# Expert up projection read and multiplied in halves of 896 columns instead of blocks of 256

**Profile.** How to read it: one execution, slowest core, us unless ns; L and a number is a source line. 1 busy time by engine, 2 the same in 40 slices (tenths; PEclk the granted TensorE clock), 3 DMA queues, 4 the chain that set the end, 5 groups by cost and what they waited for, 6 DMA issues and landing times.

```text
span 2030.0 us, 31329 instructions
## 1 busy us (share of the span) xinstructions
PE 1919.4 (95%) x11802; PEld 1664.5 (82%) x11802; DVE 1193.3 (59%) x1739; ACT 907.2 (45%) x1218; POOL 58.8 (3%) x79
## 2 busy tenths in 40 slices
PE   8898998999998999999989988899799999999997
PEld 5798667788886887678869766899799999999996
DVE  1654864444444333224446666466568889888987
ACT  2523662222223332112233454233467777777773
POOL 0000210000000000000000021000000000000000
PEclk8899997999998999999989889799799999999998
DMA  8333440123232433533234443255289999999994
GB/s 271 97 107 101 143 134 15 54 92 104 90 97 62 124 98 114 157 87 94 66 109 139 125 159 123 64 177 175 88 274 326 325 333 349 313 323 325 354 317 177
DMA packets 300942, 339.23 MB, mean 167 GB/s; under 512 B 13456, under 2 KB 274984, under 8 KB 300848
## 3 DMA queue, kind: packets, MB, share of 16 engines
q1 hardware_dynamic: 287520, 295.17, 45.6%
q0 software_dynamic: 11552, 42.47, 6.5%
q10 hardware_dynamic: 1776, 0.27, 0.1%
HBM read 336.83 MB, written 1.05 MB: 166 GB/s over the span
## 4 chain that ended last, share of the span: by engine, by line
PE 89%; DVE 6%; ACT 3%; DMA 1%; issue 1%; SPq 0%; DVEq 0%; POOL 0%; POOLq 0%; ACTq 0%
PE psA L571 64%; PE psB L571 22%; DMA half_raw<-w_mod 1%; PE psA L669 1%; DVE half_lo L1420 1%; PE psA L713 1%; ACT whi L1139 1%; DVE wlo L1420 1%; PE psA L1013 1%; DVE hf L1528 1%; DVE tmp L1420 0%; ACT headsT L1139 0%; ACT L1139 0%; DVE brlo L1420 0%; DVE hlo L1541 0%
## 5 line engine op out<-in xcount | busy, mean ns | idle before, releaser
L1420 DVE TENSOR_TENSOR wlo<-raw,whi 128x1024 fp32r<-128x1024 f32 x212 | 250.2, 1222 | 523.5 <-ACT whi L1139 523.2
L1139 ACT ACTIVATE whi<-raw 128x1024 fp32r<-128x1024 f32 x212 | 212.8, 1051 | 613.5 <-PE psA L571 562.9
L1420 DVE TENSOR_TENSOR elo<-eraw,ehi 128x1024 fp32r<-128x1024 f32 x336 | 398.3, 1222 | 77.4 <-ACT ehi L1139 76.0
L1139 ACT ACTIVATE ehi<-eraw 128x1024 fp32r<-128x1024 f32 x336 | 341.7, 1054 | 107.3 <-PE psB L571 65.6
L571 PE MATMUL psA<-hhi,whi 128*128 128x512 f32 (+1 forms) x864 | 313.3, 363 | 8.8 <-DVE hlo L1541 3.4
L571 PE MATMUL psA<-hlo,whi 128*128 128x512 f32 (+1 forms) x864 | 312.4, 362 | 0.0
L571 PE MATMUL psA<-hhi,wlo 128*128 128x512 f32 (+1 forms) x864 | 312.2, 361 | 0.0
L571 PE MATMUL psA<-ehi,ghi 128*128 128x256 f32 x896 | 257.7, 288 | 0.4 <-ACT glo L1139 0.4
L571 PE MATMUL psA<-ehi,glo 128*128 128x256 f32 x896 | 254.2, 284 | 0.0
L571 PE MATMUL psA<-elo,ghi 128*128 128x256 f32 x896 | 254.2, 284 | 0.0
L571 PEld LDWEIGHTS psA<-hhi,whi 128*128 128x128 f32 x864 | 166.2, 192 | 34.3 <-issue 3.7
(11 more groups left out here) (240 smaller groups left out, 3091.2 us busy)
## 6 DMA issues: line engine op xcount, KB each, us to landing
eraw<-moe_w SPq DMA_DIRECT2D x336, 512.0 KB, 5.3
raw<-w_in SPq DMA_DIRECT2D x104, 512.0 KB, 4.6
half_raw<-w_mod POOLq DMA_DIRECT2D x64, 512.0 KB, 4.2
raw<-ffn_w SPq DMA_DIRECT2D x60, 512.0 KB, 4.1
modring<-w_mod SPq DMA_DIRECT2D x8, 1024.0 KB, 12.0
raw<-w_branch SPq DMA_DIRECT2D x16, 512.0 KB, 4.4
raw<-w_out SPq DMA_DIRECT2D x16, 512.0 KB, 4.1
modfull<-w_mod POOLq DMA_DIRECT2D x8, 1024.0 KB, 7.8
```

Source lines behind the costliest of these rows:

```text
L1139: return nc.scalar.activation(out, in_, func, **k)
L1420: return V.tensor_tensor(out, a, b, op)
```

**Timings so far.**

| what | value |
|---|---|
| three timed executions | 2023.88, 2028.16, 2033.20 us (median 2028.16) |
| profiled execution, span | 2030.0 us |
| TensorE busy | 1919.4 us, 95% |
| VectorE busy | 1193.3 us, 59% |
| ScalarE busy | 907.2 us, 45% |
| chain that ended last | TensorE 89%, VectorE 6%, ScalarE 3%, DMA 1% |
| expert weight transfers | 336 of 512 KB, first issued at 1439.6 us, last at 1998.4 us |
| a transfer, issue to landing (median) | 5.3 us |

**Computes.**

```python
def swiglu(h, w1, w3, w2):
    return (jax.nn.silu(h @ w1) * (h @ w3)) @ w2
...
def moe_swiglu(h, router_w, router_b, w1, w3, w2):
    logits = (h @ router_w + router_b).astype(jnp.float32)
    top_v, top_i = lax.top_k(logits, TOP_K)
    p = jax.nn.softmax(top_v, axis=-1)
    combine = jnp.sum(jax.nn.one_hot(top_i, N_EXPERTS, dtype=jnp.float32) * p[..., None], axis=-2)
    out = combine[..., 0:1].astype(h.dtype) * swiglu(h, w1[0], w3[0], w2[0])
    for e in range(1, N_EXPERTS):
        out = out + combine[..., e:e + 1].astype(h.dtype) * swiglu(h, w1[e], w3[e], w2[e])
    return out
```

**Patch.** The up projection is cut in two halves of 896 columns. A unit is now two k-chunks (256 rows) of w1 or w3 by 896 columns: four units of w1, four of w3, then the same for the second half, so 16 up units of 896 KB, two transfers each, with rows of 3.5 KB. Each k-chunk is six matmuls: three of 512 and three of 384 columns, into two banks of psA for w1 and two for w3. Silu, the product, the seven transposes and the split come once in each half, on 896 columns. The last two chunks of w2 are units of their own, of half the size, so that an expert has 24 units in place of 21. The raw ring has four buffers, the rings of high and low parts stay at three. A few semaphores of the routing are merged, and the slot weights (cw) go to another column of psA.

```diff
-UPS = DFE // UC
-DOWNS = EXP_CHUNKS // 2
-GU = 2 * UPS + DOWNS
...
+UPN = DFE // 2
+UPB = UPN - 512
+UPC = UPN // P
+UPQ = 4
+UPU = 4 * UPQ
+DOWN_ROWS = tuple((2 * j, 2 * j + 2) for j in range(6)) + ((12, 13), (13, 14))
+GU = UPU + len(DOWN_ROWS)
 
...
 RING = 3
-assert GU % RING == 0 and UNIT == 2 * D
+RAW_RING = 4
+assert GU % RING == 0 and GU % RAW_RING == 0 and UNIT == 2 * D
+
+
+def half_size(u):
+
+    return UPN if u < UPU else (DOWN_ROWS[u - UPU][1] - DOWN_ROWS[u - UPU][0]) * D // 2
+
+
+def half_of(u, h):
+
+    return slice(h * half_size(u), (h + 1) * half_size(u))
...
-        eraw = at("eraw", [P, 3, UNIT], F32, base)
+        eraw = [at(f"eraw{s}", [P, UNIT], F32, x) for s, x in enumerate((base, base + 4 * UNIT, base + 8 * UNIT, region + 24 * UNIT))]
         ehi = at("ehi", [P, 3, UNIT], F32R, base + 12 * UNIT)
...
-        eup = at("eup", [P, 2, UC], F32, hregion + 8 * DFE + 8 * D)
...
+        eup = at("eup", [P, UPN], F32, hregion + 8 * DFE + 8 * D)
...
-                        name = "moe_w2" if u >= 2 * UPS else ("moe_w1", "moe_w3")[u % 2]
+                        up = u < UPU
+                        name = ("moe_w1", "moe_w3")[u // UPQ % 2] if up else "moe_w2"
...
                         for k, half in enumerate(UPPER_FIRST):
-                            at_zero = u in (0, 1, 2 * UPS)
-                            if (not first or u >= RING) and not (at_zero and k):
-
-                                sp.wait_ge(elo_ready, e * (2 * GU) + (2 * (u - RING) + (2 if at_zero else k + 1)))
-                            if u < 2 * UPS:
-                                dst = eraw[:, u % RING].rearrange("p (c n) -> p c n", c=KC)
-                                col, c = (u // 2) * UC, half * (KC // 2)
-                                dst, part = dst[:, c:c + KC // 2], src[:, c:c + KC // 2, col:col + UC]
+                            alike = same_halves(u, RAW_RING)
+                            if (not first or u >= RAW_RING) and (alike or not k):
+
+                                sp.wait_ge(elo_ready, e * (2 * GU) + (2 * (u - RAW_RING) + (k + 1 if alike else 2)))
+                            dst = eraw[u % RAW_RING][:, half_of(u, half)]
+                            if up:
+                                col = u // (2 * UPQ) * UPN
+                                part = src[:, 2 * (u % UPQ) + half, col:col + UPN]
                             else:
-                                c = 2 * (u - 2 * UPS) + half
-                                dst = eraw[:, u % RING].rearrange("p (c n) -> p c n", c=2)
-                                dst, part = dst[:, half:half + 1], src[:, c:c + 1, :]
-                            sp.dma_start(dst, part).then_inc(eraw_landed[u % RING][half], 16)
+                                a, b = DOWN_ROWS[u - UPU]
+                                part = src[:, a + half, :] if b - a == 2 else src[:, a, half * D // 2:(half + 1) * D // 2]
+                            sp.dma_start(dst, part).then_inc(eraw_landed[u % RAW_RING][half], 16)
...
-                        for u in range(RING, GU):
+                        for u in range(RAW_RING, GU):
...
-                                last = mm(psA[:, 3, 0:1], gat[:, b, :].bitcast(F32), w_, b == 0, b == LBLK - 1)
+                                last = mm(psA[:, 1, 511:512], gat[:, b, :].bitcast(F32), w_, b == 0, b == LBLK - 1)
...
-                        pe.wait_ge(eup_ready, e * UPS + (i + 1))
-                        if not (isinstance(e, int) and e == 0 and i == 0):
-                            pe.wait_ge(eupT_lo_ready, e * UPS + i)
-                        for y in range(2):
-                            last = nc.tensor.transpose(psA[:, 2, y * P:(y + 1) * P], eup[:, i % 2, y * P:(y + 1) * P], ident[:])
+                        pe.wait_ge(eup_ready, e * 2 + (i + 1))
+                        for y in range(UPC):
+                            last = nc.tensor.transpose(psA[:, 2 + y // 4, (y % 4) * P:(y % 4 + 1) * P], eup[:, y * P:(y + 1) * P], ident[:])
...
-                        for u in range(2 * UPS):
-                            i, which = divmod(u, 2)
+                        for u in range(UPU):
+                            i, (which, q) = u // (2 * UPQ), divmod(u % (2 * UPQ), UPQ)
                             arrived3(e, u)
-                            if not (first and i == 0):
-
-                                pe.wait_ge(eup_ready if which else eup_silu, e * UPS + i)
-                            for k in range(KC):
-                                last = mm3(psA[:, which, 0:UC], (ghi[:, k, :], glo[:, k, :]),
-                                           (ehi[:, u % RING, k * UC:(k + 1) * UC], elo[:, u % RING, k * UC:(k + 1) * UC]),
-                                           k == 0, k == KC - 1)
+                            if u == 0:
+                                pe.wait_ge(cw_placed, e + 1)
+                            if q == 0 and not (first and i == 0):
+
+                                pe.wait_ge(eupT_lo_ready if which else eup_silu, e * 2 + i)
+                            for h in range(2):
+                                k = 2 * q + h
+                                for part, cols in enumerate((512, UPB)):
+                                    at_ = h * UPN + part * 512
+                                    last = mm3(psA[:, 2 * which + part, 0:cols], (ghi[:, k, :], glo[:, k, :]),
+                                               (ehi[:, u % RING, at_:at_ + cols], elo[:, u % RING, at_:at_ + cols]),
+                                               k == 0, k == KC - 1)
                             last.then_inc(ew_used, 1)
-                            if which and i:
-                                turn_up(e, i - 1)
+                            if u == 2 * UPQ:
+                                turn_up(e, 0)
                             if first and u in (3, 7):
 
                                 half = u // 4
-                                pe.wait_ge(pos_placed if half else pos_copied, 1)
+                                pe.wait_ge(pos_placed if half else combine_copied, 1)
                                 spread_routing(range(4 * half, 4 * half + 4), psB[:, 2:4, :], pos_spread)
...
-                        for j in range(DOWNS):
-                            u = 2 * UPS + j
+                        for j, (a, b) in enumerate(DOWN_ROWS):
+                            u = UPU + j
                             s_ = u % RING
                             arrived3(e, u)
-                            pe.wait_ge(eupT_lo_ready, e * UPS + (j + 1))
...
-                            for y in range(2):
+                            for y in range(b - a):
                                 for half in range(2):
                                     col = y * D + half * 512
-                                    last = mm3(psB[:, 2 + half, :], (eupT_hi[:, 2 * j + y, :], eupT_lo[:, 2 * j + y, :]),
+                                    last = mm3(psB[:, 2 + half, :], (eupT_hi[:, a + y, :], eupT_lo[:, a + y, :]),
                                                (ehi[:, s_, col:col + 512], elo[:, s_, col:col + 512]),
-                                               j == 0 and y == 0, j == DOWNS - 1 and y == 1)
+                                               a + y == 0, a + y == EXP_CHUNKS - 1)
...
                             if j == 1:
-                                turn_up(e, UPS - 1)
+                                turn_up(e, 1)
...
-                        s_ = u % RING
                         for h in UPPER_FIRST:
-                            act.wait_ge(eraw_landed[s_][h], e * (16 * GU // RING) + 16 * (u // RING + 1))
-                            part = slice(h * HALF, (h + 1) * HALF)
-                            f(ehi[:, s_, part], eraw[:, s_, part], ACT.Copy).then_inc(ehi_ready, 1)
+                            act.wait_ge(eraw_landed[u % RAW_RING][h], e * (16 * GU // RAW_RING) + 16 * (u // RAW_RING + 1))
+                            f(ehi[:, u % RING, half_of(u % GU, h)], eraw[u % RAW_RING][:, half_of(u % GU, h)], ACT.Copy).then_inc(ehi_ready, 1)
...
                     def place_up(e, i):
-                        act.wait_ge(eup_turned, e * UPS + (i + 1))
-                        f(eupT_hi[:, 2 * i:2 * i + 2, :].rearrange("p c n -> p (c n)"), psA[:, 2, 0:2 * P], ACT.Copy).then_inc(eupT_hi_ready, 1)
+                        act.wait_ge(eup_turned, e * 2 + (i + 1))
+                        f(eupT_hi[:, UPC * i:UPC * (i + 1), :].rearrange("p c n -> p (c n)"),
+                          psA[:, 2:4, :].rearrange("p a n -> p (a n)")[:, 0:UPN], ACT.Copy).then_inc(eupT_hi_ready, 1)
...
-                            i, which = divmod(u, 2)
                             act.wait_ge(ew_used, e * GU + (u + 1))
-                            if u < 2 * UPS and not which:
-                                if not (first and i < 2):
-                                    act.wait_ge(eup_ready, e * UPS + (i - 1))
```

(125 more changed lines are left out.)

**Outcome.** Change in run time: +0.27%.

The change made the kernel very slightly slower. Over eight executions each, timed in turn, the median went from 2028.83 to 2033.38 us, ratio 1.0027 with a 95% interval of 1.0014 to 1.004. Timed again later, twelve executions beside seventeen of the kernel before, the ratio came out at 1.0009, interval 0.9997 to 1.0021, so that this second timing alone does not tell the two apart. The forecast was 2017 us.

A forecast was written before the change was run, and what follows sets the result against it. The prediction took TensorE to bound the expert part through its matmul count, with DMA close behind. Savings of 17 us over eight experts less 6 us of waits gave 2028 - 17 + 6 = 2017 us, range 2005 to 2031.

The forecast's parts named there:

- What bounds the stage: Expert part: TensorE sets the pace, busy all 4.00 us of both windows; the matmul count lies on the path.
- longer rows: Expert weight transfers: DMA is close behind TensorE; longer rows move it from the limit, by itself freeing no TensorE time.
- Fewer, wider matmuls: Up part: 0.402 us for the new pair against 0.420 per 896-column k-chunk, 96 x 0.018 = 1.7 us saved an expert.
- Fewer changes to transposes: Expert part: fewer changes from matmuls to transposes and back save perhaps 0.4 us.
- Waits at the change of experts: Before each expert's first unit: TensorE waits while VectorE makes first low parts and ylo, 0.8 us an expert, 6 in all.
- The sum: Whole kernel over eight experts: 17 us saved, 6 us given back, 2028 - 17 + 6 = 2017 us.
- The rival: Up part: VectorE becomes the limit, TensorE waits some 4 us an expert, near 2043 us; slower by over 0.5%: 0.13.

**Why the prediction was wrong.**

The forecast was 2017 us, 11 us under the kernel before, and the changed kernel was no faster than the one before: 2033.38 against 2028.83 us, and 2031.30 against 2029.20 us in a second timing. The main cause is that TensorE waits 1.33 us in each expert of the loop, because two half-size units stand just ahead of the next expert, and this uses up the 1.04 us that the fewer, wider matmuls save. The forecast had both terms with the right sign and both mis-sized: a gain of 2.1 us an expert and waits of 0.8.

**What bounds the stage.** The prediction said that TensorE sets the pace in the experts and that longer rows by themselves free no time on it. That held: between 1500 and 2000 us ScalarE's waits for weights went from 15.6 us to none, and the stage did not get shorter. But the longer rows did not remove those waits by themselves, as the prediction had it. With the same rows of 3.5 KB and three raw buffers in place of four, ScalarE waited 58.3 us for weights and the kernel took 2051.48 us. The fourth raw buffer, to which the prediction gave no term, is what keeps the transfers off the path.

**Fewer, wider matmuls: 1.7 us an expert.** The mechanism was right and the size was off: it measured 1.15. Matmuls of 512 and 384 columns were put at 0.228 and 0.174 us from start to start and measured 0.232 and 0.176. The pair is 0.408 us where three and a half matmuls of 256 took 0.420, which gives 96 x 0.012 = 1.15 us. The forecast had 0.402 us for the pair, worked out from the difference of two durations in the profile, and 6 ns of error in it are a third of the whole gain. That the pair is of unequal widths costs nothing: with two matmuls of 448 columns instead, a chunk took the same 1.22 us.

**Fewer changes to transposes: 0.4 us.** The forecast gave no working for this term, and nothing came of it. In the kernel before, two transposes took 0.135 us, and the first matmul behind them cost 0.08 us extra, which makes 7 x 0.135 + 5 x 0.08 = 1.35 us an expert. In the changed kernel seven in a row take 0.68 us, so 2 x 0.68 + 0.08 = 1.44 us. Matmuls and transposes of the up part together fell from 41.64 to 40.60 us (with no waits in them, as measured in the kernel with the half-size units in the middle): 1.04 us an expert instead of 2.1.

**Waits at the change of experts: 0.8 us.** The forecast named the right place and reason, the half-size units ahead of the next expert with rings that still hold three units, but its 0.8 us were an estimate without working. The waits measured 1.33 us: 0.88 us before the first up matmul, and 0.45 us in the up part (0.24 us behind ylo, the rest in slower first matmuls after each wait). What the forecast did not count is the time before VectorE can begin: VectorE stood idle for 1.83 us because ScalarE's high part was itself held until TensorE was done with the last full-sized unit, and TensorE then had only 2.8 us of matmuls left before the next expert. This is the main cause of the outcome. With the two half-size units moved to the middle of the down part, beside the two gathers, and nothing else changed, these waits were gone, an expert took 66.0 us instead of 67.1, and the kernel 2019.02 us, 0.49% faster than before where the change as made was 0.09 to 0.27% slower. Of these 0.49% the trace shows 0.3% in this stage, 548.3 us from the first up matmul to the end against 554.3.

**The sum.** Per expert in the loop: -1.04 + 0.45 + 0.88 us, less 0.09 us in the scatters (whose first matmul no longer stands behind transposes) and 0.03 us elsewhere, is +0.17 us, and the time of an expert in the loop went from 66.91 to 67.08 us. The six experts in the loop made 0.9 us and the last one 0.7 us, while the first was 0.2 us shorter. Another 0.5 us lie behind the last down matmul, in work that the change does not touch, where TensorE's clock fell to 1.2 GHz sooner: 2 us in all. The forecast had 8 x (-2.1 + 0.8), 11 us less. The gain came out at half its forecast and the waits two thirds above theirs. Of the 1.47 us an expert between forecast and measurement the missing gain makes 1.06, the larger waits 0.53, and the rest went the other way. Both misses were to the slow side, and the small difference of the two changed its sign.

**What the timed medians add.** The first comparison, 4.5 us apart, is 2.5 us more than the stage accounts for. The second gives 2.1 us. The remainder goes with the mean granted clock (median 0.947 for the changed kernel, 0.950 for the one before); the stage took the same 556.3 us in both traces of the changed kernel. Why the clock differed stays open.

**The rival.** "VectorE becomes the limit through the up part, TensorE waits some 4 us an expert" was the way to 2043 us. It came about once in an expert and in small, as the 0.24 us behind ylo. VectorE still had 43.2 us of idle time ahead of its 896-column low parts, and with the half-size units moved, and VectorE's work unchanged, TensorE ran through the up part without a stop. Too little time ahead of the next expert, not too much work for VectorE, is what stops TensorE here.

**What to carry to other kernels.**

In a ring, the time that a helper engine has for its work is that of the units between, not their number. Where units of two sizes share a ring, put the short ones where the consuming engine has other work, and full ones ahead of the point where a new phase begins. The Trainium skill, in "Perfetto Trace Analysis", section "Optimization Strategy", says that the same gap coming again and again on the engine that should be saturated can mean that there is not room enough for the next tile, by the number of buffers or the sizes of tiles. The traces agree: the gap of 0.7 to 0.9 us stood ahead of every expert but the first, and it went when the sizes in the ring came in another order.

A gain from saving fixed costs of instructions is to be priced by the distance of starts, of just the width in question, before it is set against a wait of the same size. And when two traces are compared, compare from the first instruction of the changed stage, not the spans.

**What the runs showed of the hardware.**

- Start to start, float32r matmuls that each load new weights took 0.120 us at 256 columns, 0.176 at 384, 0.204 at 448 and 0.227 to 0.232 at 512, all at granted clock 1.00. The Trainium skill, in "TensorE: Matmul & The Clock Gate", section "Wait — 56ns, not 53.3ns?", states for matmuls back to back the number of columns divided by 2.4 GHz and about 2.5 ns on top. By that division, an estimate, the columns alone would take 0.107, 0.160, 0.187 and 0.213 us, so each matmul here costs 13 to 19 ns besides, five times the 2.5 ns or more, and not less for the wide ones. Here the measurement decides.
- With rows of 3.5 and 4 KB the DMA engines carried up to 421 GB/s in a slice of the changed kernel, where the 1 KB rows of the kernel before ran level at 348 GB/s (first row before, second after; 40 slices of 1.75 us from 1700 us on; the slices of 384 to 403 GB/s in the first row have the 4 KB rows of w2 in flight):

```profile
GB/s 348 348 348 348 349 348 348 384 391 398 403 400 403 384 293 213 382 260 295 190 262 313 120 374 147 323 366 338 352 353 346 313 328 353 342 358 346 349 348 350
```

```profile
GB/s 420 406 393 313 379 372 321 356 375 365 400 412 421 262 146 204 168 369 92 78 403 129 375 324 330 293 311 320 389 336 363 315 340 389 410 406 412 420 401 404
```

- Executions of one kernel were granted mean clocks of 0.944 to 0.953, and each 0.001 went with 1.1 to 1.8 us of time. From the lowest to the highest that is about 10 us or more, several times the effect of the change.
